# Recurrence: both groups of four heads share 17 slots, the second with its own banks and matrices, and their group norms stand behind held-back gate quarters

## What was changed

Each of the 17 slots now holds the step of both groups, followed by two or three quarters (five in the first slot). The second group gets matrices of its own, partly in room that other tensors use at other times, and its own two banks; transpositions, Gram matrices, logits, turned probabilities and values share two side banks. Turned tiles come behind the second quarter of a slot. Nine quarters of the gate projections are held back until after the recurrence, and the group norms of both groups stand between them. The attention's high and low parts are made in one piece behind the second stage of the norm (`own_out`), and the load of `p` moves there (`p_load`).

```diff
+        gram_b = ExitStack()
+        AM1 = sb("AM1", [P, 2, 4, CHUNK], F32, gram_b)
+        LK1 = sb("LK1", [P, 2, 4, CHUNK], F32, gram_b)
+        MM1 = sb("MM1", [P, 2, 4, CHUNK], F32, gram_b)
+        YM1 = sb("YM1", [P, 2, 4, CHUNK], F32, gram_b)
+        gram_b.close()
+        outer_b = ExitStack()
+        WU1 = sb("WU1", [P, 2, 4, P], F32, outer_b)
+        MAT1 = sb("MAT1", [P, 2, 4, CHUNK], F32, outer_b)
+        SAO1 = sb("SAO1", [P, 2, 4, CHUNK], F32, outer_b)
+        outer_b.close()
...
+        AMs, LKs, MMs, YMs = (AM, AM1), (LK, LK1), (MM, MM1), (YM, YM1)
+        WUs, MATs, SAOs = (WU, WU1), (MAT, MAT1), (SAO, SAO1)
+        NNs = (NN, in_quarters(SQT[:, :, :]))
+        MCs = (in_quarters(ACC[:, :, :]), low_up[:, :].rearrange("p (h q c) -> p h q c", h=2, q=4))
+        MBs = (MB, in_quarters(SGT[:, 14:16, :]))
+        RHSs = (RHS, SGT[:, 4:8, :].rearrange("p (h a) (b c) -> p h (a b) c", h=2, c=P))
+        TOKs = ([TOK[:, k, :, :] for k in range(3)], [in_tokens(SGT[:, 8 + 2 * k:10 + 2 * k, :]) for k in range(3)])
+        ST8s = (ST8, AI[:, 0:2, :].rearrange("p a (b l v) -> p (a b) l v", l=2, v=HALF))
+        GTs = (GT, AI[:, 2:3, :].rearrange("p o (a l v) -> p (o a) l v", l=2, v=HALF))
+        YQs = (SQT, ACC)
...
-        def recurrence(g):
-            return [[("grams", g, 0)], [("level_y", g, 0), ("tok", g, 2)], [("level_n", g, 0), ("grams", g, 1)],
-                    [("level_y", g, 1)], [("level_n", g, 1), ("tok", g, 3)], [("level_y", g, 2), ("lv", g)],
-                    [("level_n", g, 2), ("tok", g, 0)], [("level_y", g, 3), ("tok", g, 1)],
-                    [("level_n", g, 3), ("grams", g, 2)], [("level_y", g, 4)], [("level_n", g, 4)], [("apply", g)],
-                    [("chunks", g)], [("scan", g, 2)], [("scan", g, 3)], [("sa", g), ("state", g)], [("yt", g)]]
-
-        first, then = recurrence(0), recurrence(1)
-        for n, step in ((4, "gn"), (6, "gn2"), (8, "gn3"), (10, "gn4")):
-            then[n].append((step, 0))
-        own = {n: [] for n in range(len(first) * 2)}
-        for p, at in enumerate((9, 13, 18, 22)):
-            own[at] += [("mlog", p), ("madd", 2 * p), ("madd", 2 * p + 1)]
-            own[at + 1] += [("mnorm", 2 * p), ("mnorm", 2 * p + 1)]
-            own[at + 2].append(("mturn", 2 * p))
-            own[at + 3].append(("mturn", 2 * p + 1))
-            own[at + 4].append(("mpv", p))
+        def both_groups(name, *args):
+            return [(name, g, *args) for g in range(2)]
+
+        slots = [both_groups("grams", 0)]
+        for lvl in range(5):
+            slots += [both_groups("level_y", lvl), both_groups("level_n", lvl)]
+        slots += [both_groups("apply"), both_groups("chunks"), both_groups("scan", 2), both_groups("scan", 3),
+                  both_groups("sa") + both_groups("state"), both_groups("yt")]
+        beside = {2: [("grams", 0, 1)], 3: [("grams", 1, 1)], 4: both_groups("lv"), 5: [("grams", 0, 2)], 6: [("mlog", 0)],
+                  7: [("grams", 1, 2)], 8: [("mlog", 1)], 9: [("mpv", 0)], 10: [("mlog", 2)], 12: [("mpv", 1)],
+                  13: [("mlog", 3)], 14: [("mpv", 2)], 16: [("mpv", 3)]}
+        turned_in = {1: both_groups("tok", 2), 4: both_groups("tok", 3), 10: both_groups("tok", 0), 11: both_groups("tok", 1)}
+        turned_in.update({at: [("mturn", 2 * p), ("mturn", 2 * p + 1)] for p, at in enumerate((7, 9, 12, 14))})
+        SHARE = {0: 5, 13: 2, 16: 2}
         fills_ = [("fill", u, half, part) for u in range(U_QA + 1, U_PA) for half in range(2) for part in range(2)]
...
-        slots = first + then
-        SHARE = {0: 4, 5: 1, 7: 1, 12: 0, 15: 1, 16: 1, 18: 1, 21: 1, 22: 1, 24: 1}
         splits = []
         def quarters(k):
-            return [fills_.pop(0) for _ in range(k) if fills_]
-
-        def only(n, *names):
-            return [x for x in own[n] if x[0] in names]
-
-        for n, slot in enumerate(slots):
-            share = SHARE.get(n, 2)
-            steps = list(slot)
-            last = [steps.pop()] if n in (19, 23, 25) else []
-            second += steps + ([("low_late", U_QA + AHEAD, 1)] if n == 0 else [])
-            turn_first = only(n, "mturn") if n == 15 else []
-            second += turn_first
-            second += splits
-            begun = len(second)
-            second += only(n, "mnorm")
-            if last:
-                before_last = 2 if n == 23 else 1
-                second += quarters(before_last) + last
-                share -= before_last
-            second += only(n, "mlog", "madd", "mpv")
-            if n in (11, 21, 24, 25):
-                second += quarters(1) + only(n, "mturn") + quarters(share - 1)
-            elif n == 20:
-                second += quarters(share) + only(n, "mturn")
-            elif turn_first:
-                second += quarters(share)
-            else:
-                second += only(n, "mturn") + quarters(share)
-            splits = [("fill_split", x[1], x[2]) for x in second[begun:] if x[0] == "fill" and x[3] == 0]
+            got = [fills_.pop(0) for _ in range(k) if fills_]
+            splits.extend(("fill_split", x[1], x[2]) for x in got if x[3] == 0)
+            return got
+
+        def converted():
+            got = list(splits)
+            splits.clear()
+            return got
+
+        asked = []
+        for n, steps in enumerate(slots):
+            share = SHARE.get(n, 3)
+            second += steps + beside.get(n, []) + ([("low_late", U_QA + AHEAD, 1)] if n == 0 else [])
+            second += converted()
+            second += [("mnorm", h) for h in asked]
+            asked = []
+            for name, *args in beside.get(n, []):
+                if name == "mlog":
+                    asked = [2 * args[0], 2 * args[0] + 1]
+            second += [("madd", h) for h in asked]
+            second += quarters(2) + turned_in.get(n, []) + quarters(share - 2)
             if n == 2:
                 second += [("stats", 6, 0), ("h",)]
-            if n in (27, 31):
-                second += [("gate_sig", 0, 4), ("p_in",)] if n == 27 else [("gate_sig", 4, 6)]
-            if n == 13:
+            if n == 5:
                 second += [("shift_in", 3)]
-            if n == 15:
+            if n == 6:
                 second += [("shift", 3)]
-            if n == 16:
+            if n == 8:
                 second += [("z_silu",)]
-        second += fills_ + splits
-        second += [("gate_sig", 6, 8)]
-        for n, u in enumerate((U_PA, U_PA + 1)):
+        second += converted() + [("gate_sig", 0, 5)] + quarters(1)
+        second += both_groups("gn") + [("p_load",)] + converted() + quarters(3) + both_groups("gn2") + [("own_out",)] + converted()
+        second += quarters(3) + both_groups("gn3") + converted() + quarters(len(fills_)) + both_groups("gn4") + converted()
+        second += [("gate_sig", 5, 8)]
+        for u in (U_PA, U_PA + 1):
             for half in range(2):
-                second += [(("gn", "gn2", "gn3", "gn4")[2 * n + half], 1), ("fill", u, half)]
+                second += [("fill", u, half)] + ([("p_in",)] if (u, half) == (U_PA + 1, 0) else [])
         second += [("unit_pb", U_PB), ("unit_pb", U_PB + 1)]
         second += [("out2_first",)] + [("unit_out2", U_OUT2 + j) for j in range(4)]
         second += [("eup", 0), ("stats", 7, 0), ("eup", 1), ("root",), ("eup", 2), ("eup", 3), ("post",)]
         second += [("unit_egate", U_EGATE + j) for j in range(4)]
         plan += second
...
-        NA, NB, NC = OUT0, OUT1, LOG0
-        TOK_BANK = (LOG1, TR, NC, TR)
-        GRAM_BANKS = ((NA, NB), (LOG1, TR), (LOG1, TR))
-        GN = LOG1
-        OWN_LOG = (LOG1, TR)
+        A_, B_, SIDE = (OUT0, ST), (OUT1, LOG0), (LOG1, TR)
+        PAIR = (both, middle)
+        OWN_LOG = SIDE
+
+        def gram_banks(g, wave):
+            return (A_[g], B_[g]) if wave == 0 else SIDE
 
         def turn_bank(h):
-            return (TR, LOG1)[h % 2] if h < 6 else (LOG1, TR)[h % 2]
+            return SIDE[h % 2]
...
                     pe.wait_ge(rv_done, 6)
-                    nc.tensor.matmul(STAT[:, 0:T], ones[:, :], ACC[:, 0, :], start=True, stop=True,
-                                     skip_group_check=True).then_inc(stat_done, 1)
+                    claim(TR)
+                    nc.tensor.matmul(ps[TR][:, 0:T], ones[:, :], ACC[:, 0, :], start=True, stop=True,
+                                     skip_group_check=True).then_inc(filled[TR], 1)
                     return
...
             def mpv(p):
-                b = ST
+                b = SIDE[0]
                 full(b)
                 dve.wait_ge(za_done, p // 2 + 1)
                 nc.vector.tensor_tensor(ZA[:, p, :], ps[b][:, 0:T], ZA[:, p, :], ALU.mult).then_inc(own_y, 1)
                 dve.wait_ge(own_y, p + 1)
                 dve.sem_inc(taken[b], 1)
-                dve.wait_ge(yah_ready, p + 1)
-                lower(YAL[:, p, :], ZA[:, p, :], None, YAH[:, p, :]).then_inc(yal_ready, 1)
+
```

(179 more changed lines are left out.)

201 lines of the change are left out of this document (94 added, 107 removed).

## What the kernel has to compute

```python
def _rwkv7_time_mix(cols, mu, w0, w_up, a0, a_up, k_k, k_a, r_k, ln_w, ln_b):
    ...
    def step(state, inp):
        r_t, w_t, k_t, v_t, a_t, b_t = inp
        sa = jnp.einsum('bhvk,bhk->bhv', state, a_t)
        state = (state * w_t[:, :, None, :] + sa[..., None] * b_t[:, :, None, :]
                 + v_t[..., None] * k_t[:, :, None, :])
        return state, jnp.einsum('bhvk,bhk->bhv', state, r_t)

    s0 = jnp.zeros((bsz, B_HEADS, B_HEAD_DIM, B_HEAD_DIM), jnp.float32)
    _, y = lax.scan(step, s0, xs)
    y = jnp.moveaxis(y, 0, 1)
    mean = jnp.mean(y, axis=-1, keepdims=True)
    var = jnp.mean(jnp.square(y - mean), axis=-1, keepdims=True)
    y = ((y - mean) * lax.rsqrt(var + GN_EPS)).reshape(bsz, seq, B_WIDTH) * ln_w + ln_b
    bonus = jnp.sum(rh * kh * r_k, axis=-1, keepdims=True) * vh
    return y + bonus.reshape(bsz, seq, B_WIDTH), z

def second_block(...):
    ...
        y_a = _moba_attention(qa, ka, va, rel_bias) * jax.nn.silu(za.reshape(bsz, seq, A_WIDTH).astype(jnp.float32))
        y_b, z_b = _rwkv7_time_mix(b_cols, ...)
        y_b = y_b * jax.nn.silu(z_b)
        merged = (jax.nn.sigmoid(gate_a) * (y_a.astype(p_a.dtype) @ p_a[i])
                  + jax.nn.sigmoid(gate_b) * (y_b.astype(p_b.dtype) @ p_b[i]))
        y = merged.astype(w_out.dtype) @ w_out[i]
```

## The kernel as it stood

| | before |
|---|---|
| measured, median of three | 882.45 us |
| span of the profiled execution | 879.6 us |
| TensorE (matmul) busy | 865.4 us, 98% |
| VectorE busy | 670.6 us, 76% |
| ScalarE busy | 483.1 us, 55% |
| GpSimd busy | 119.7 us, 14% |
| granted TensorE clock | 9 or more tenths in all 40 slices |

### Its profile

The page is one execution under the profiler, slowest core; times in us unless marked ns, Lnnn a source line. Parts: engine busy times, 40 slices in busy tenths (PEclk is TensorE's granted clock), DMA queues, the critical chain, the costliest instruction groups (busy, mean ns, idle before and its releaser), DMA issues. The chain is left out here.

```text
span 879.6 us, 19235 instructions
## 1 busy us (share of the span) xinstructions
PE 865.4 (98%) x7612; PEld 787.6 (90%) x7612; DVE 670.6 (76%) x999; ACT 483.1 (55%) x779; POOL 119.7 (14%) x136
## 2 busy tenths in 40 slices
PE   7999999999999999999999999999999999999998
PEld 7998888888889988888888888899999888899998
DVE  6996887787777776868877767786996778757875
ACT  5674465555545566745555554458724564544453
POOL 2003300000122000050000007640008010000010
PEclk9999999999999999999999999999999999999999
DMA  9543455554557432254555445574533443243451
GB/s 337 182 155 124 156 189 191 191 191 146 184 182 253 159 130 99 94 190 155 188 191 190 171 165 193 193 264 155 185 120 133 135 119 89 98 145 125 152 205 48
DMA packets 23410, 144.50 MB, mean 164 GB/s; under 512 B 2968, under 2 KB 3224, under 8 KB 9648
## 3 DMA queue, kind: packets, MB, share of 16 engines
q1 hardware_dynamic: 22032, 140.26, 46.6%
q0 software_dynamic: 1168, 3.23, 1.6%
q10 hardware_dynamic: 144, 0.06, 0.0%
HBM read 142.47 MB, written 1.06 MB: 163 GB/s over the span
## 5 line engine op out<-in xcount | busy, mean ns | idle before, releaser
L2120 DVE TENSOR_TENSOR lo<-raw,hi 128x1024 fp32r<-128x1024 f32 (+1 forms) x210 | 244.1, 1205 | 10.8 <-ACT hi L1521 7.7
L592 PE MATMUL ps<-X,hi 128*128 128x512 f32 x704 | 221.1, 395 | 0.0
L579 PE MATMUL ps<-X,hi 128*128 128x256 f32 x600 | 174.1, 290 | 0.2
L580 PE MATMUL ps<-X,hi 128*128 128x256 f32 x600 | 169.7, 283 | 0.0
L581 PE MATMUL ps<-X,lo 128*128 128x256 f32 x600 | 169.6, 283 | 0.0
L589 PEld LDWEIGHTS ps<-X,lo 128*128 128x128 f32 x704 | 132.0, 188 | 33.4 <-issue 1.9
L589 PE MATMUL ps<-X,lo 128*128 128x256 f32 x704 | 139.5, 279 | 1.1 <-DVE X L2135 1.0
L1521 ACT ACTIVATE hi<-raw 128x1024 fp32r<-128x1024 f32 (+1 forms) x109 | 107.8, 989 | 25.1 <-DMA raw<-in_down 13.3
L579 PEld LDWEIGHTS ps<-X,hi 128*128 128x128 f32 x600 | 114.8, 191 | 4.8 <-issue 3.3
L580 PEld LDWEIGHTS ps<-X,hi 128*128 128x128 f32 x600 | 115.0, 192 | 0.4 <-issue 0.2
L581 PEld LDWEIGHTS ps<-X,lo 128*128 128x128 f32 x600 | 114.9, 192 | 0.0
(11 more groups left out here) (400 smaller groups left out, 1444.6 us busy)
## 6 DMA issues: line engine op xcount, KB each, us to landing
raw<-in_wide SPq DMA_DIRECT2D x106, 1024.0 KB, 4.9
raw<-in_down SPq DMA_DIRECT2D x32, 704.0 KB, 4.1
BI<-bias_table POOLq DMA_DIRECT2D x16, 128.0 KB, 4.8
raw<-in_wide SPq DMA_DIRECT2D x3, 512.0 KB, 8.4
X<-in_x SPq DMA_DIRECT2D x1, 1024.0 KB, 12.3
WG<-in_group SPq DMA_DIRECT2D x1, 768.0 KB, 16.8
out<-X SPq DMA_DIRECT2D x3, 256.0 KB, 2.4
cmask<-in_masks POOLq DMA_DIRECT2D x1, 544.0 KB, 6.7
```

The lines of the kernel that those rows point to most:

```text
L579: nc.tensor.matmul(dst, wh, xh, start=first, stop=False, skip_group_check=True)
L580: nc.tensor.matmul(dst, wh, xl, start=False, stop=False, skip_group_check=True)
L592: return nc.tensor.matmul(bank, wh, x, start=False, stop=last, skip_group_check=True)
L2120: nc.vector.tensor_tensor(lo[:, s, a:b], raw[:, s, a:b], hi[:, s, a:b].bitcast(F32), ALU.subtract).then_inc(lo_ready, 1)
```

## Timing with the edit

The edit cost 0.79% of the run time.

The kernel after took 889.65 us, the median of six runs (886.06 to 891.82), against 882.0 us before in the same runs: a ratio of 1.0079, 95% interval 1.006 to 1.0099. It is 7.65 us slower; 880.8 us had been forecast.

A forecast was written before the change was run, and what follows sets the result against it. TensorE was taken to set the time where the change acts. At most 6.1 us of idle time and seams saved, against 4.5 us of new waiting, gave 882.4 - 6.1 + 4.5 = 880.8 us, range 876 to 886.

The forecast's parts named there:

- old idle time: TensorE's idle time in the windows from 680 to 760 us before the change: at most 3.5 us to be won.
- seams: Switches between runs of projection quarters and small products: about 0.16 us per run, 16 fewer runs, 2.6 us saved.
- new waiting: TensorE waiting for VectorE's longer list in joined slots: 6 us less overlap with old waits, say 4.5 us lost.
- VectorE normalises a pair too late: Logits to transposition: VectorE needs some 12.5 us, TensorE about 10.5; about 2 us of waiting at three of four pairs.
- Group norm behind nine held-back quarters should hide.: After the recurrence: group norm was to hide behind the held-back projection quarters, adding nothing to the sum.
- The products themselves stay as they are.: TensorE's products, and the 60 quarters, were to stay unchanged; no cost or gain was put in the sum.
- The strongest way to the other side: VectorE's backlog carries across slots, two shared side banks free late: waits reach 11 us, time 887 us; slower given 0.33.

## Review

### Why the prediction was wrong

The main cause is time in which TensorE waited, at three places that the joined order created: 12.7 us in the profiled execution against 3.3 us before. With all three loosened the kernel took 879.26 us, below the 882.35 us of the kernel before beside it; with the first two of the list below loosened, 881.3 us; with one, 883.2 to 886.6 us. The prediction had set 3.5 us of old idle time and 2.6 us of seams against 4.5 us of new waiting; two of the three places stood in its sum with nothing.

- *VectorE normalises a pair too late.* This was forecast, and rightly: about 2 us at three of four pairs of heads were expected, 1.90, 1.57 and 1.44 us came. From a pair's logits to its transposition VectorE was to need 12.5 us and TensorE 10.5; they needed 13.1 and 11.2 us, so both were put too short by much the same, and that the wait came out so close is in part luck. With the normalising moved ahead of the slot's recurrence steps, and nothing else, the kernel took 883.19 us.
- *"Group norm behind nine held-back quarters should hide."* This step failed. (A quarter is 12 projection products; nine of them were kept for the time after the recurrence.) The small norm stages do hide; what they do to the engines' order does not. ScalarE works its list in order, and its roundings of the norm's result waited 4.38 and 2.19 us for VectorE; a table load and three sigmoids followed, and only then the next weights. TensorE waited 1.28 and 2.55 us at the product with `p_a`. The term was set at 0 and measured 3.8 us. With the last norm stages put between the halves of the products with `p_a` and the three sigmoids behind them, and nothing else, the kernel took 884.02 us.
- *"The products themselves stay as they are."* This step failed too. Their work stays, but not how densely they stand. With both groups in a slot, 160 to 192 small products followed one another where 116 had been the most, and TensorE stood still 1.31, 1.21 and 1.41 us with no engine to wait for. In all four kernels that keep both groups' products back to back the three gaps lay at the same products, and each ended 1.2 to 1.6 us after a packet of the instruction queue had landed. With one projection quarter between the groups' steps in those three slots they shrank to 0.9 us together, and the kernel took 886.59 us; what is left of them, 0.67 and 0.19 us, ended as long after a packet. That instructions came late is the reading that fits all of this; which packets belonged to TensorE the trace does not say, so it stays a reading. The term was not in the sum and measured 3.9 us.
- The Trainium skill, "Runtime: NRT & Kernel Launch", section "Instruction fetch mechanics", says that each engine's instructions are fetched in blocks of 16 KiB by a DMA queue of its own and that the fetch stays hidden because issuing is slower. The packets of one instruction queue agree (0.82 MB in 50), those of a second are half as large (0.13 MB in 16). That the fetch stays hidden does not hold in this case, if late instructions are what made the three gaps.
- *The seams.* A seam between a run of projection products and small products was priced at 0.16 us from one lone quarter, and some 45 such runs were counted before and 29 after: 16 fewer, 2.6 us. Price and count were both off. From the first Gram product to the product with `p_b` the traces have the same 816 projection products and 2,038 small ones, in 39 runs of projection products before and 28 after: 11 fewer. Runs that were added again cost 0.35 us each with a quarter put between the groups' steps in every slot (the first eight, which can be read by themselves), and 0.44 us each where three were added to the kernel with both other places loosened. So 11 fewer save 3.9 to 4.8 us. The trace agrees: that stretch grew by 5.70 us, while waits grew by 9.4 us and a fall of the clock took 1.3 us, which leaves 5.0 us saved. This error was in the change's favour and hid in part what the others cost.
- *The clock.* It was left out. Behind the first wait of 1.90 us the granted clock was 0.50 (1.2 GHz) for a while, and the same work took 4.07 instead of 2.74 us. It does not happen in every execution: the six runs of the kernel after have mean clocks of 0.990 to 0.998. The two with 0.997 and 0.998 took 886.06 and 886.87 us; runs of the kernel before with these clocks took 881.3 to 883.0 us. So 3 to 5.6 us of the slowdown are there at equal clock, and the rest, 2 to 4.6 us of the median, goes with a lower clock. In the profiled execution it fell behind one of the new waits and was low for longer at the program's start; where it fell in the other runs no trace shows.
- *The strongest way to the other side* was named as VectorE's backlog and side banks (PSUM banks that several steps share) that come free late, with waits of 11 us and a time of 887 us. The amount was close to the 12.7 us by luck, for the makeup was another: no step of the triangular inverse waited for VectorE, and the side banks held TensorE up nowhere in the kernel after. They did so only in edited kernels: 1.30 us with normalising first, 0.9 us with a quarter between the groups' steps in every slot.

In sum, at equal clock: 9.4 us more waiting, less 3.9 to 4.8 us of seams, and 0.8 us behind the stretch make 5.4 to 6.3 us, somewhat more than the 3 to 5.6 us between runs of equal clock.

### What to carry to other kernels

Joining two dependent chains in one slot does save TensorE seams, here about 0.4 us each. But a step that TensorE reaches after a fixed number of fillers must be costed by VectorE's whole list ahead of it. The same goes for work put "behind" a filler: look at what stands behind it in that engine's list, above all a table load or a wait, before calling it hidden. Put what is needed next (normalising, the next weights' conversion) ahead of what is only needed later. And where a trace shows TensorE idle without a releaser in or behind a long unbroken run of very small products, part that run with large ones: three runs of 160 to 192 cost as much here as the whole end of the norm. Part that run alone, for 17 such seams cost more than the three gaps.

### What the runs showed of the hardware that had not been expected

- TensorE can stand still 0.9 to 1.7 us in or just behind a run of 160 or more 64x64 products that come every 0.015 to 0.018 us, with nothing to wait for in the program. It recurred at the same products in every kernel with the same order; with large products halfway it shrank to 0.7 us or less, or went. Short or long, from 0.2 to 1.7 us, each such gap ended 1.2 to 1.6 us after a packet of the instruction queue had landed.
- The granted clock can fall to 0.50 behind a wait as short as 1.90 us, and did not in another kernel behind one of 1.91 us at the same place. The cost was 1.3 us on 2.7 us of work. The Trainium skill, "TensorE: Matmul & The Clock Gate", section "Part 1: The HAM clock gate (the "warmup" mystery)", states that there are these two levels alone, 1.2 and 2.4 GHz; windows of 2 us with 0.50 and with 1.00 agree.
- A switch between small float32 products and the large products and back costs 0.35 to 0.44 us, more than twice what the starts around one lone quarter show.
